# The two halves of a split weight: products with the high half for all row tiles, then those with the low half

## The diff under test

For every piece the products with the high half are made for all row tiles first, behind a wait for the high half alone, and then the products with the low half for all row tiles, behind a wait for the low half. In the general function the first and last piece of a chunk keep the old order and the wait for the low half ahead of everything, and so do the last four pieces where they are taken row tile by row tile. In the gate-up phases the last piece of each half waits for the low half inside the first row tile. The number of products is the same.

```diff
-        def mm3(pe, bank, act_hi, act_lo, slot, start, stop):
+        def mm_high(pe, bank, act_hi, act_lo, slot, start):
             pe.matmul(bank, act_hi, hi[:, slot, :], start=start, stop=False)
             pe.matmul(bank, act_lo, hi[:, slot, :], start=False, stop=False)
+        def mm_low(pe, bank, act_hi, slot, stop):
             return pe.matmul(bank, act_hi, lo[:, slot, :], start=False, stop=stop)
...
             for j in range(joint):
                 if before:
                     before(j)
-                pe.wait_ge(S["lo_made"], p0 + j + 1)
-                for t in range(nt):
-                    product(j, t)
+                if 0 < j < kts - 1:
+                    pe.wait_ge(S["hi_made"], p0 + j + 1)
+                    for t in range(nt):
+                        high_product(j, t)
+                    pe.wait_ge(S["lo_made"], p0 + j + 1)
+                    for t in range(nt):
+                        low_product(j, t)
+                else:
+                    pe.wait_ge(S["lo_made"], p0 + j + 1)
+                    for t in range(nt):
+                        high_product(j, t)
+                        low_product(j, t)
...
@@ gate_up
-                        pe.wait_ge(S["lo_made"], p0 + j + 1)
+                        pe.wait_ge(S["hi_made"], p0 + j + 1)
...
-                            last = mm3(pe, acc[2 * half + t][:], h1[0][:, kt, t * P:(t + 1) * P],
-                                       h1[1][:, kt, t * P:(t + 1) * P], (p0 + j) % RING, kt == 0, kt == KT - 1)
-                            if kt == KT - 1 and t == 0:
-                                last.then_inc(S["acc_done"], 1)
+                            mm_high(pe, acc[2 * half + t][:], h1[0][:, kt, t * P:(t + 1) * P],
+                                    h1[1][:, kt, t * P:(t + 1) * P], (p0 + j) % RING, kt == 0)
+                            if kt == KT - 1:
+                                pe.wait_ge(S["lo_made"], p0 + j + 1)
+                                last = mm_low(pe, acc[2 * half + t][:], h1[0][:, kt, t * P:(t + 1) * P],
+                                              (p0 + j) % RING, True)
+                                if t == 0:
+                                    last.then_inc(S["acc_done"], 1)
+                        if kt < KT - 1:
+                            pe.wait_ge(S["lo_made"], p0 + j + 1)
+                            for t in range(2):
+                                last = mm_low(pe, acc[2 * half + t][:], h1[0][:, kt, t * P:(t + 1) * P],
+                                              (p0 + j) % RING, False)
                         last.then_inc(S["pieces_used"], 1)
```

More of the change, by code:

```diff
@@ L431, in chunk_pieces, with high_product @@
         def chunk_pieces(pe, src, nt, p0, kts, bank, free, after=None, before=None, apart=False, between=None):
-            def product(j, t):
+            def high_product(j, t):
                 if j == 0:
@@ L438, in product, with low_product @@
                 kt = kt_of(j)
-                last = mm3(pe, bank[t][:], src(0, kt, t), src(1, kt, t), (p0 + j) % RING, j == 0, j == kts - 1)
+                mm_high(pe, bank[t][:], src(0, kt, t), src(1, kt, t), (p0 + j) % RING, j == 0)
+            def low_product(j, t):
+                last = mm_low(pe, bank[t][:], src(0, kt_of(j), t), (p0 + j) % RING, j == kts - 1)
                 if j == kts - 1 and t < nt - 1:
@@ L2187, in _ @@
                     kt = kt0 + kt_of(k)
-                    pe.wait_ge(S["lo_made"], ph.pieces + i + 1)
+                    pe.wait_ge(S["hi_made"], ph.pieces + i + 1)
                     for t in range(2):
@@ L2193, in _ @@
                         tt = slice(t * P, (t + 1) * P)
-                        last = mm3(pe, acc[2 * (c % 2) + t][:], oT_hi[:, kt, tt], o_lo(kt, tt), (ph.pieces + i) % RING,
-                                   kt == 0, kt == KT - 1)
+                        mm_high(pe, acc[2 * (c % 2) + t][:], oT_hi[:, kt, tt], o_lo(kt, tt), (ph.pieces + i) % RING,
+                                kt == 0)
+                    pe.wait_ge(S["lo_made"], ph.pieces + i + 1)
+                    for t in range(2):
+                        last = mm_low(pe, acc[2 * (c % 2) + t][:], oT_hi[:, kt, t * P:(t + 1) * P], (ph.pieces + i) % RING,
+                                      kt == KT - 1)
                         if kt == KT - 1 and t == 0:
@@ L2240, in z_stream @@
                         pe.wait_ge(S["tg_lo"], nph.groups + j + 1)
-                    pe.wait_ge(S["lo_made"], ph.pieces + p + 1)
+                    pe.wait_ge(S["hi_made"], ph.pieces + p + 1)
                     for t in range(2):
@@ L2244, in z_stream @@
                             pe.wait_ge(S["acc_taken"], ph.taken - 4 + 2 * c + t + 1)
-                        last = mm3(pe, acc[2 * c + t][:], hT_tile(0, kt, t), hT_tile(1, kt, t), (ph.pieces + p) % RING,
-                                   j == 0, j == KT - 1)
+                        mm_high(pe, acc[2 * c + t][:], hT_tile(0, kt, t), hT_tile(1, kt, t), (ph.pieces + p) % RING,
+                                j == 0)
+                    pe.wait_ge(S["lo_made"], ph.pieces + p + 1)
+                    for t in range(2):
+                        last = mm_low(pe, acc[2 * c + t][:], hT_tile(0, kt, t), (ph.pieces + p) % RING, j == KT - 1)
                         if j == KT - 1 and t == 0:
```

## The program it belongs to

```python
# first block
x = x + 0.5 * swiglu(rms_norm(x, ffn1_norm), ffn1_w_gu, ffn1_w_down)   # 2048 -> 2*5632 -> 2048
proj = rms_norm(x, mix_norm) @ w_in                                    # then two kinds of attention
x = x + concat([out_a, out_b]) @ w_out
x = x + 0.5 * swiglu(rms_norm(x, ffn2_norm), ffn2_w_gu, ffn2_w_down)
x = rms_norm(x, out_norm)
# second block: two layers on x and a context of 256 rows
shift, scale, gate = split(silu(c) @ w_mod + b_mod, 3)
p = (rms_norm(x, norm_g) * (1 + scale) + shift) @ w_in                 # 2048 -> 6656
x = x + gate * mix(pool, neighbourhood attention, convolution) @ w_out
```

## Baseline

| | |
|---|---|
| time, median of 3 runs | 3353.92 us (3353.39 to 3360.77) |
| the profiled execution | 3355.29 us, span 3353.5 us |
| TensorE matmuls busy | 3272.9 us (98%) |
| TensorE weight loads busy | 2646.0 us (79%) |
| VectorE busy | 2270.8 us (68%) |
| ScalarE busy | 1535.3 us (46%) |
| DMA | 614.21 MB, mean 183 GB/s |
| mean granted TensorE clock | 0.995 of full speed |
| chain that ended last | PE 78%, DVE 9%, DMA 8%, ACT 4% |

### Its profile

One profiled execution on the slowest core, in us unless ns is written; L12 is line 12 of the kernel. 1 busy time (PEld: TensorE's weight loads), 2 busy tenths in 40 slices (PEclk: granted clock), 3 DMA queues, 4 the chain that ended last, 5 costly groups with the idle time before them and its releaser, 6 DMA issues.

```text
span 3353.5 us, 40635 instructions
## 1 busy us (share of the span) xinstructions
PE 3272.9 (98%) x15142; PEld 2646.0 (79%) x15142; DVE 2270.8 (68%) x4132; ACT 1535.3 (46%) x2872; POOL 18.5 (1%) x38
## 2 busy tenths in 40 slices
PE   9999999999999999999999999999999998999998
PEld 7888888888888788887888788888867775788766
DVE  6888788776776788888877533557565345746665
ACT  6444444446665544444555422222265334422464
POOL 0000000000000000000000000000000000000000
PEclk9999999999999999999999999999999999999999
DMA  7777777776455777777777332333312235533524
GB/s 274 260 254 260 259 255 262 248 255 200 146 153 177 260 256 252 263 261 262 261 264 244 128 95 82 104 94 94 101 54 101 82 92 173 178 113 101 166 85 155
DMA packets 284996, 614.21 MB, mean 183 GB/s; under 512 B 18624, under 2 KB 21248, under 8 KB 282880
## 3 DMA queue, kind: packets, MB, share of 16 engines
q1 hardware_dynamic: 280800, 596.71, 54.9%
q0 software_dynamic: 2624, 11.47, 1.1%
q10 hardware_dynamic: 1376, 3.44, 0.3%
HBM read 605.26 MB, written 6.29 MB: 182 GB/s over the span
## 4 chain that ended last, share of the span: by engine, by line
PE 78%; DVE 9%; DMA 8%; ACT 4%; issue 1%; SPq 0%; ACTq 0%; DVEq 0%
PE acc L424 24%; PE acc L426 23%; PE acc L425 23%; DMA raw<-ffn_w_gu 7%; DVE lo L419 3%; ACT hi L415 2%; DVE cgw L1214 1%; DVE mw L1216 1%; PE acc L2397 1%; PE tp L2376 1%; PE acc L2362 1%; DMA raw<-ffn_w_down 1%; PE tp L2335 1%; ACT pr L1042 0%; PE tp L1972 0%
## 5 line engine op out<-in xcount | busy, mean ns | idle before, releaser
L415 ACT ACTIVATE hi<-raw 128x512 fp32r<-128x512 f32 x1808 | 1116.2, 630 | 1580.8 <-PE acc L426 1282.0
L419 DVE TENSOR_TENSOR lo<-raw,hi 128x512 fp32r<-128x512 f32 x1808 | 1208.9, 689 | 891.1 <-ACT hi L415 883.0
L424 PE MATMUL acc<-hi,hT_hi 128*128 128x512 f32 x1760 | 700.6, 398 | 34.3 <-DVE lo L419 15.9
L424 PE MATMUL acc<-hi,h_hi 128*128 128x512 f32 x1696 | 674.3, 398 | 14.3 <-DVE lo L419 11.1
L425 PE MATMUL acc<-hi,hT_lo 128*128 128x512 f32 x1760 | 687.0, 390 | 0.0
L426 PE MATMUL acc<-lo,hT_hi 128*128 128x512 f32 x1760 | 686.9, 390 | 0.0
L426 PE MATMUL acc<-lo,h_hi 128*128 128x512 f32 x1696 | 662.8, 391 | 0.0
L425 PE MATMUL acc<-hi,h_lo 128*128 128x512 f32 x1696 | 661.9, 390 | 0.0
L424 PEld LDWEIGHTS acc<-hi,hT_hi 128*128 128x128 f32 x1760 | 331.3, 188 | 125.7 <-issue 24.3
L424 PEld LDWEIGHTS acc<-hi,h_hi 128*128 128x128 f32 x1696 | 319.3, 188 | 94.5 <-DVE lo L419 25.8
L426 PEld LDWEIGHTS acc<-lo,hT_hi 128*128 128x128 f32 x1760 | 331.2, 188 | 69.9
(11 more groups left out here) (281 smaller groups left out, 2093.6 us busy)
## 6 DMA issues: line engine op xcount, KB each, us to landing
raw<-ffn_w_gu SPq DMA_DIRECT2D x352, 512.0 KB, 5.4
raw<-w_in SPq DMA_DIRECT2D x280, 512.0 KB, 3.8
mw<-wmt SPq DMA_DIRECT2D x192, 512.0 KB, 5.3
raw<-ffn_w_down SPq DMA_DIRECT2D x176, 512.0 KB, 5.3
raw<-w_out SPq DMA_DIRECT2D x96, 512.0 KB, 4.2
ball<-rpbx SPq DMA_DIRECT2D x8, 768.0 KB, 10.4
x_rest<-x POOLq DMA_DIRECT2D x2, 2048.0 KB, 9.5
x<-x_rest SPq DMA_DIRECT2D x2, 2048.0 KB, 7.8
```

The source lines that it names most:

```text
L415: act.activation(hi[:, g % RING, :], raw_piece(g), ACT.Copy).then_inc(S["hi_made"], 1)
L419: dve.tensor_tensor(lo[:, g % RING, :], raw_piece(g), hi[:, g % RING, :].bitcast(F32), ALU.subtract).then_inc(S["lo_made"], 1)
L424: pe.matmul(bank, act_hi, hi[:, slot, :], start=start, stop=False)
```

## On the chip

New time over old: 0.9963, so close to no change.

The changed kernel takes 3342.94 us (median of 5 runs, 3337.64 to 3348.36) against 3353.92 us (5 runs, 3350.94 to 3360.77): 11 us less, ratio 0.9963 with a 95% interval of 0.9946 to 0.9979, which is 7 to 18 us. The profiled execution took 3342.18 us, its span 3340.4 us (3353.5 us before).

What follows compares the result with a forecast made beforehand. TensorE, 98% busy, was taken to bound the kernel; of 44.6 us of waits for the low half about 33 us would be gained and 9 us given back, so 3353.9 - 24 = 3330 us, range 3314 to 3347.

Steps and rivals of the forecast that it cites:

- Main cause: At each piece's first weight load: waits on the low half, 44.6 us over 70, can each shrink by up to 0.69 us.
- The extra waits: At each piece's second wait: counted as free, since the weight load right behind a wait starts as punctually as the others.
- strongest danger: Some 2,000 extra waits each hold back the prefetched weight load by 0.02 us, 40 us in all: 3370 us; slower 0.05.
- the repayment: At late gate-up transfers: a TensorE that stalls less meets the next one sooner, giving back 9 us.
- The count of what each wait could lose: Of 44.6 us, 42 us after normal spacing; about 33 us after long waits and first and last pieces.
- The stall that the prediction took as its example: Late transfer near 402 us: TensorE, due at 403.36 us, started at 403.62 us; nothing would be left of that wait.

## Afterwards

### Why the kernel became faster, and why by less than was predicted

**Main cause, as forecast.** The products with a piece's high half no longer wait for VectorE's subtraction of the low half (0.69 us), and four of them at 0.227 us cover it. With order and waits of the changed kernel, but every wait moved back to the low half, the kernel took 3350.44 us beside 3352.52 us (ratio 0.9992, interval 0.9983 to 1.0001), where the full change has 3342.94 us beside 3353.92 us, a ratio of 0.9963 (0.9946 to 0.9979). So the earlier start makes most of the gain. In the two profiles the weight loads' waits for either half fell from 44.6 us in 70 waits to 29.9 us in 45; less 0.04 us of normal spacing for each of the 25 that went, that is 13.7 us, and the spans differ by 13.1 us. That these two agree so well is in part luck: the kernel with every wait for the low half shows 34.1 us in its profile, 10.5 us less than the kernel before, and its span is 5.0 us shorter with no earlier start.

**The extra waits cost nothing measurable.** The prediction counted them as free because the weight load behind a wait starts as punctually as the others, and named as its strongest danger 0.02 us for each of some 2,000, 3370 us in all. (There are 1,808 pieces, of which some keep a single wait, so the count is under 1,850 and the price under 37 us.) The run with both waits kept and no earlier start was not slower: its interval ends at 1.0001. It has the new order too, so what is shown is that the two together cost nothing. "TensorE: Matmul & The Clock Gate" in the Trainium skill, section "Part 2: What happens when you issue a matmul", says that matmuls stay in program order and that only weight loads are pulled ahead. This trace agrees: the products start in the order in which they are written, and when one of the changed kernel waited for its high half until 370.93 us, the next started at 371.27 us, behind it.

**The size: 24 us forecast, 11 us measured (7 to 18 us by the interval).** The measured 3342.94 us lies within the stated 3314 to 3347 us because that range is wide; its middle misses by 13 us. The step that failed is the repayment. The prediction took some 33 us of the waits for the low half as saved, and put what is given back at 9 us. The count of what each wait could lose was fair: in the profile before only 7.3 of the 44.6 us lay ahead of the end of ScalarE's copy, and 56 of the 70 waits had the high half made before TensorE was due. What was wrong is how much of it lasts. In the changed kernel's profile 20.0 us lie ahead of the end of that copy, 12.7 us more than before, and another 5.1 us are at the second wait, for the low half. The waits for either half fell by 13.7 us, not by 24: some 19 of the 33 us were given back, not 9. Two mechanisms give it back, and a third thing could not be known from one profile:

- *Where transfers are late, a stall won is met again at the next one.* The stall that the prediction took as its example, 0.52 us, had the high half ready in time and could vanish. But where the pace is that of the transfers, a TensorE that is 0.69 us ahead waits that much longer at the next late piece, now for the high half: what is won is one subtraction for the stretch and not one per stall. This is read from the waits and not shown by a run of its own; the sizes agree. The two gate-up phases had 18.6 us of the waits (12.2 and 6.4 us), and the change in them alone gave 3 us (ratio 0.9990, interval 0.9980 to 0.9999). That the transfers are the late source there is shown by cutting the modulation transfers to an eighth: the waits for the low half in these phases fell from 18.6 to 2.7 us, and the kernel before from 3352.52 to 3340.67 us (ratio 0.9961, interval 0.9946 to 0.9976). ScalarE's own wait for gate-up transfers rose with the change, from 243.8 to 272.1 us, and to 283.9 us with the change in the gate-up phases alone, where the kernel with every wait for the low half has 233.4 us: TensorE, stalled less, comes round to the next late transfer sooner.

- *A stretch whose pace is set by other engines.* Between 2700 and 3130 us weight loads waited 12.6 us for the low half, and nearly all of it was counted as gain. There the pace belongs to a ring of ScalarE and VectorE: VectorE scales an activation tile (`tm`), ScalarE makes its high half (`hT_hi`) and then a weight piece's, VectorE the piece's low half and then the next `tm`. The timeline of the kernel before shows the start of four turns of it:

```profile
2820.16 0.51 ACT L715 ACTIVATE hT_hi<-tm,mB 128x256 fp32r<-128x256 f32 x1 [2.76 <-DVE tm L1193]
...
2820.57 1.14 ACT L415 ACTIVATE hi<-raw 128x512 fp32r<-128x512 f32 x2
...
2821.22 0.69 DVE L419 TENSOR_TENSOR lo<-raw,hi 128x512 fp32r<-128x512 f32 x1 [1.10 <-ACT hi L415]
...
2822.82 0.41 DVE L1193 TENSOR_TENSOR tm<-zst,cgw 128x256 f32<-128x256 f32 x1
...
2823.27 0.51 ACT L715 ACTIVATE hT_hi<-tm,mB 128x256 fp32r<-128x256 f32 x1 [1.57 <-DVE tm L1193]
...
2827.86 0.51 ACT L715 ACTIVATE hT_hi<-tm,mB 128x256 fp32r<-128x256 f32 x1 [1.09 <-DVE tm L1193]
...
2831.50 0.51 ACT L715 ACTIVATE hT_hi<-tm,mB 128x256 fp32r<-128x256 f32 x1 [1.57 <-DVE tm L1193]
```

  and that of the changed kernel the same four:

```profile
2809.05 0.51 ACT L732 ACTIVATE hT_hi<-tm,mB 128x256 fp32r<-128x256 f32 x1 [2.76 <-DVE tm L1210]
2809.46 1.14 ACT L415 ACTIVATE hi<-raw 128x512 fp32r<-128x512 f32 x2
2810.11 0.69 DVE L419 TENSOR_TENSOR lo<-raw,hi 128x512 fp32r<-128x512 f32 x1 [1.10 <-ACT hi L415]
2810.13 0.19 PEld L424 LDWEIGHTS acc<-hi,hT_hi 128*128 128x128 f32 x1 [1.10 <-ACT hi L415]
...
2812.16 0.51 ACT L732 ACTIVATE hT_hi<-tm,mB 128x256 fp32r<-128x256 f32 x1 [1.56 <-DVE tm L1210]
...
2816.75 0.51 ACT L732 ACTIVATE hT_hi<-tm,mB 128x256 fp32r<-128x256 f32 x1 [1.09 <-DVE tm L1210]
...
2820.38 0.51 ACT L732 ACTIVATE hT_hi<-tm,mB 128x256 fp32r<-128x256 f32 x1 [1.57 <-DVE tm L1210]
```

  The steps are 3.11, 4.59 and 3.64 us before, and 3.11, 4.59 and 3.63 us after. TensorE is not in this ring. It starts each piece earlier against the ring and then waits for the next high half: waits for the low half fell from 12.6 to 2.0 us (1.5 and, at the second wait, 0.5), but 6.9 us for the high half came, and waits for `hT_lo` rose from 4.6 to 7.4 us. The stretch from 2006.4 to 2879.7 us in the profile before (first and last product with `pmat`) is 873.3 us long and 872.3 us after: 1 us saved, about one subtraction. With light modulation transfers it is 872.9 and 872.1 us without and with the change, and 873.0 us with the change in everything but the gate-up phases. (Two other kernels that start nothing earlier in this stretch took 876.8 and 877.2 us for it, with a granted clock of 0.90 between 2425 and 2460 us, where the kernel before has 1.00.) That the ring sets this pace is read from the traces; no run broke it.

- *One profile cannot tell what such a phase has to give.* The first gate-up phase, with products that wait for the low half, shows 12.2 us of such waits in the kernel before, 10.1 us with the change in everything but these phases, and 6.3 us in the kernel with the new order and every wait for the low half; the two phases together 18.6, 20.0 and 13.4 us. So the profile before was not an unusual one, and this spread does not explain the missing 13 us. But it is as large as the effect: the two phases were 6.6 us shorter in the changed kernel's profile (5.4 and 1.2 us), where the change in them alone gave 3 us, and they were 7 us shorter in the kernel that starts nothing earlier. The change in everything else gave 5.0 us (0.9985, interval 0.9977 to 0.9994). How the gain divides is open within these intervals.

**Busy time did not tell.** TensorE's matmuls were busy 98% before and after, 3272.9 and 3267.2 us, though no product was added or removed. The Trainium skill, "Perfetto Trace Analysis", section "Identifying the Most-Contended Engine", calls matmul busy time no good measure of how close TensorE is to its limit; this trace agrees: part of a stall lies under the modelled end of the product before it (a load that idled 1.14 us stands beside a product that idled 0.71 us).

### What to carry to other kernels

When a wait for the last link of a chain (transfer, copy, subtraction) is to be relaxed, ask two things of each stall: how much of it lies behind the new release, and what sets the pace of the stretch. The first limits what one stall can give; where a transfer or a ring of other engines sets the pace, it is won once for the stretch and not at every stall. Splitting the work so that the part which needs the early link comes first, for all tiles, is worth doing when it costs no product, and here its additional waits cost nothing that could be measured. Before a stretch's waits are summed into a forecast of some 0.5%, compare them with a second profile: here one stretch showed 12.2, 10.1 and 6.3 us of them in three kernels that start nothing earlier in it.

### What the runs showed of the hardware

A long stall costs a second time, after it ends. After TensorE had waited 10.13 us for a w_in piece in the changed kernel, its products started 0.43 us apart, not 0.23 us:

```profile
2764.25 0.76 PE L424 MATMUL acc<-hi,hT_hi 128*128 128x512 f32 x1 [10.13 <-ACT hi L415]
2764.81 0.63 PE L425 MATMUL acc<-hi,hT_lo 128*128 128x512 f32 x1
2765.24 0.63 PE L424 MATMUL acc<-hi,hT_hi 128*128 128x512 f32 x1
2765.66 0.63 PE L425 MATMUL acc<-hi,hT_lo 128*128 128x512 f32 x1
```

The busy times by stretch give the granted clock there as 0.50, that is 1.2 GHz of 2.4, and as 1.00 in an undisturbed stretch of the same kernel (engines in the order PE, PEld, DVE, ACT, POOL, then clock, DMA share and GB/s):

```profile
2764.30:2767.00 2.70, 2.70 (x7) 2.01 (x8) 1.60 (x4) 1.55 (x3) 0.00 (x0) 0.50 0.56 213
...
400.00:403.00 3.00, 3.00 (x15) 2.49 (x14) 2.85 (x5) 0.69 (x2) 0.00 (x0) 1.00 0.92 330
```

"TensorE: Matmul & The Clock Gate" in the Trainium skill, section "Part 1: The HAM clock gate", names these two rates and ties the lower one to an engine that was idle; the rows agree. Shorter stalls went either way. The kernel before had such a place at 1109.10:1111.90 us too (clock 0.50), behind three waits of 1.5 to 2.5 us, and the changed kernel had none there (clock 1.00 in 1085:1130 us, 0.96 before) behind three waits of up to 2.5 us. The changed kernel in turn had one at 2836:2839 us (clock 0.50), around a stall of 2.55 us, where the kernel before, with 2.45 us at the same place, had 1.00 (2835:2860 us). At 0.2 us lost per product such a place costs about 1.4 us for seven products (an estimate), and as each profile has one of its own, they do not explain the difference between the two.
